# A decoder block on eight cores: attention scores as pairs of 64-row matmuls

**Profile.** How to read it: one execution, slowest core, us unless ns; L and a number is a source line. 1 busy time by engine, 2 the same in 40 slices (tenths; PEclk the granted TensorE clock), 3 DMA queues, 4 the chain that set the end, 5 groups by cost and what they waited for, 6 DMA issues and landing times.

```text
span 1637.4 us, 32736 instructions; the slowest of 8 cores (1625.8 to 1637.4 us)
## 1 busy us (share of the span) xinstructions
PE 1542.8 (94%) x12112; PEld 955.2 (58%) x12112; DVE 627.4 (38%) x1161; ACT 988.0 (60%) x1398; POOL 66.2 (4%) x109
## 2 busy tenths in 40 slices
PE   5899999989999898999999999889999999999999
PEld 2455555568878676777777776644444444444444
DVE  3555555531353442212312334455452151241321
ACT  5777777779999797888798886732141140230220
POOL 0000000000000000000100001001100000000000
PEclk9999999999999999999999999999999999999999
DMA  9446664337464514334642126466480211202002
GB/s 280 131 120 154 144 158 139 104 69 167 100 124 110 124 40 113 95 78 109 175 111 105 40 82 199 140 212 206 132 287 27 90 40 52 95 8 77 27 17 74
DMA packets 65258, 186.45 MB, mean 114 GB/s; under 512 B 23040, under 2 KB 23680, under 8 KB 62720
## 3 DMA queue, kind: packets, MB, share of 16 engines
q1 hardware_dynamic: 60272, 154.86, 30.1%
q0 software_dynamic: 4832, 29.50, 9.9%
HBM read 178.17 MB, written 48.37 MB: 138 GB/s over the span
## 4 chain that ended last, share of the span: by engine, by line
PE 84%; ACT 5%; DMA 3%; issue 3%; DVE 3%; ACTq 0%; SPq 0%; DVEq 0%
PE psum L1411 14%; PE psum L1432 14%; PE psum L1543 13%; PE psum L1534 13%; PE psum L1484 7%; PE psum L1384 5%; PE psum L1514 3%; PE psum L1501 3%; PE psum L1372 3%; DMA arena<-xkv 2%; PE psum L1363 2%; PE psum L1392 2%; PE psum L1467 2%; ACT arena L1036 1%; ACT arena L998 1%
## 5 line engine op out<-in xcount | busy, mean ns | idle before, releaser
L1036 ACT ACTIVATE arena<-psum,arena 128x1024 bf16<-128x1024 f32 (+3 forms) x640 | 603.4, 991 | 105.1 <-PE psum L1411 98.5
L1432 PE MATMUL psum<-arena 128*128 128x129 bf16 x4352 | 352.2, 221 | 10.5 <-DVE arena L1175 7.2
L1411 PE MATMUL psum<-arena 128*128 128x256 bf16 x2176 | 342.7, 273 | 19.5 <-ACT arena L1036 17.6
L1432 PEld LDWEIGHTS psum<-arena 128*128 128x128 bf16 x4352 | 298.7, 98 | 34.5 <-issue 17.4
L1075 ACT ACTIVATE arena<-psum 128x512 f32<-128x512 f32 x128 | 76.2, 597 | 317.5 <-PE psum L1534 306.6
L1411 PEld LDWEIGHTS psum<-arena 128*128 128x128 bf16 x2176 | 197.4, 98 | 120.2 <-issue 39.8
L1534 PE MATMUL psum<-arena 128*128 128x512 bf16 x1024 | 223.6, 379 | 0.0
L1543 PE MATMUL psum<-arena 128*128 128x512 bf16 x1024 | 221.7, 379 | 0.0
L1543 PEld LDWEIGHTS psum<-arena 128*128 128x128 bf16 x1024 | 100.2, 98 | 120.8
L1534 PEld LDWEIGHTS psum<-arena 128*128 128x128 bf16 x1024 | 99.7, 98 | 118.0
L1484 PE MATMUL psum<-arena 128*128 128x512 bf16 x512 | 134.7, 381 | 10.2 <-DMA arena<-wch 6.9
(11 more groups left out here) (90 smaller groups left out, 1180.5 us busy)
## 6 DMA issues: line engine op xcount, KB each, us to landing
arena<-xkv SPq DMA_DIRECT2D x64, 512.0 KB, 5.4
arena<-wch SPq DMA_DIRECT2D x32, 768.0 KB, 5.0
w_b<-w POOLq DMA_DIRECT2D x32, 512.0 KB, 6.8
arena<-w_b SPq DMA_DIRECT2D x32, 512.0 KB, 11.8
arena<-x1s SPq DMA_DIRECT2D x32, 512.0 KB, 4.8
arena<-w_gc SPq DMA_DIRECT2D x16, 512.0 KB, 6.3
arena<-xkv SPq DMA_DIRECT2D x32, 256.0 KB, 4.6
x1s<-arena POOLq DMA_DIRECT2D x32, 256.0 KB, 4.5
```

The source lines that it names most:

```text
L1036: e.activation(out=PT[pt][:, c0:1024], in_=psum[:, 1024 * sp + c0:1024 * (sp + 1)], func=AF.Exp, scale=SCALE, bias=biasv[:, bc:bc + 1]).th ...
L1411: mm = e.matmul(bank(2 * sp + i // 2)[:, 256 * (i % 2):256 * (i % 2) + 256], lhsT=KTg[g][:, tl["h"], tl["r"] * 128:(tl["r"] + 1) * 128], r ...
L1432: mm = e.matmul(bank(4 + a // 3)[:, 129 * (a % 3):129 * (a % 3) + 129], lhsT=pt[:, a * 128:(a + 1) * 128], rhs=Vg[g][:, tl["r"], h * VS:h ...
```

**Timings so far.**

| | us |
|---|---|
| median of the runs | 1636.17 |
| profiled execution, its own time | 1638.92 |
| its span on the slowest core | 1637.4 |
| TensorE busy (matmuls) | 1542.8 (94%) |
| ScalarE busy | 988.0 (60%) |
| VectorE busy | 627.4 (38%) |
| share of TensorE in the chain that ended last | 84% |

**Computes.**

```python
h = rmsnorm(x, norm1_g)
u, q, k, v, gl = split(h @ w_in)              # pool input, q, k, v, gate logits
ya = causal_multiscale_pool(u, pool_w, pool_scale) @ w_branch_a
q = rmsnorm(q.reshape(B, S, 4, 2, 64), q_norm_g)
k = rmsnorm(k.reshape(B, S, 4, 2, 64), k_norm_g)
# per block of 128 queries:
s = einsum('bqhcd,bkhcd->bhcqk', q, k) / 8 - slopes * dist      # c = 0, 1
p = softmax(where(causal, s, -inf))
a = p[:, :, 0] - lam * p[:, :, 1]
o = einsum('bhqk,bkhv->bqhv', a, v)
yb = (rmsnorm(o, subln_g) * (1 - lambda_init)) @ w_branch_b
g = sigmoid(gl + gate_b)                      # two gates
x = x + (g[0] * ya + g[1] * yb) @ w_out
x = x + square(relu(rmsnorm(x, norm2_g) @ w_ff1)) @ w_ff2
```

**Change tried.** The scores of a query block are two matmuls of 64 rows, one for each map, with the keys and queries of that map's half of the partitions, 128 columns each, into two different banks. The padded queries and the copies that fill them are gone; loads that waited for them wait for the score matmuls, and one small load moves behind the attention. The scores lie as (map, query block) where they lay as (query block, map), so the exponential of a tile with fewer than four query blocks reads and writes two pieces. The budget of side matmuls in the second slot (s = 2) is 3 where it was 2, and the planner's clock counts 180 ns for each query block of a tile where it counted 223.

```diff
@@ projections
-                if g == NG - 1 and i == 5:
-                    put("zero_qz")
-                if g == NG - 1 and i == 6:
-                    put("qz", 0)
@@ attention
-            if idx + 1 < 16:
-                at(STARTS[idx] + 3, lambda idx=idx: put("qz", idx + 1))
...
-        at(STARTS[15] + 2, lambda: put("g2t_ld"))
...
-        bud = {3: 1, 2: 2, 1: 3, 0: 4}
+        bud = {3: 1, 2: 3, 1: 3, 0: 4}
...
-            self.pe_ns += 223 * (4 - TILES[i]["i0"])
+            self.pe_ns += 180 * (4 - TILES[i]["i0"])
@@ rest
         self.load_hT(0)
+        put("g2t_ld")
@@ loads (four of this kind)
-                        w.wait_ge("qz", 8)
+                        w.wait_ge("qk", ENDS[3] + 1)
@@ ScalarE
-                    c0 = 256 * tl["i0"]
+                    c0 = 128 * tl["i0"]
...
-                    e.activation(out=PT[pt][:, c0:1024], in_=psum[:, 1024 * sp + c0:1024 * (sp + 1)], func=AF.Exp, scale=SCALE,
-                                 bias=biasv[:, bc:bc + 1]).then_inc(S["exp"], 1)
+                    scores, probs = psum[:, 1024 * sp:1024 * (sp + 1)], PT[pt]
+                    if c0:
+                        scores = scores.rearrange("p (c t) -> p c t", c=2)[:, :, c0:512]
+                        probs = probs.rearrange("p (c t) -> p c t", c=2)[:, :, c0:512]
+                    e.activation(out=probs, in_=scores, func=AF.Exp, scale=SCALE, bias=biasv[:, bc:bc + 1]).then_inc(S["exp"], 1)
@@ VectorE
-                elif kind == "zero_qz":
...
-                elif kind == "qz":
...
-                    for c in range(2):
-                        pr = slice(64 * c, 64 * c + 64)
-                        e.tensor_copy(out=Qz[k][pr, :, 128 * c:128 * c + 128],
-                                      in_=QT[s][pr, h, :].rearrange("p (i t) -> p i t", t=128)).then_inc(S["qz"], 1)
@@ TensorE, scores
-                    w.wait_ge("qz", 4 + 2 * idx)
+                    r0 = tl["r"] * 128
                     for i in range(tl["i0"], 4):
                         g = 4 * tl["s"] + i - tl["d"]
-                        mm = e.matmul(bank(2 * sp + i // 2)[:, 256 * (i % 2):256 * (i % 2) + 256],
-                                      lhsT=KTg[g][:, tl["h"], tl["r"] * 128:(tl["r"] + 1) * 128], rhs=Qz[idx % 2][:, i, :],
-                                      start=True, stop=True)
+                        for c in range(2):
+                            pr = slice(64 * c, 64 * c + 64)
+                            mm = e.matmul(bank(2 * sp + c)[:, 128 * i:128 * i + 128], lhsT=KTg[g][pr, tl["h"], r0:r0 + 128],
+                                          rhs=QT[tl["s"]][pr, tl["h"], i * 128:i * 128 + 128], start=True, stop=True)
                     mm.then_inc(S["qk"], 1)
@@ TensorE, values
-                            mm = e.matmul(bank(4 + a // 3)[:, 129 * (a % 3):129 * (a % 3) + 129], lhsT=pt[:, a * 128:(a + 1) * 128],
+                            mm = e.matmul(bank(4 + a // 3)[:, 129 * (a % 3):129 * (a % 3) + 129], lhsT=pt[:, (c * 4 + i) * 128:(c * 4 + i + 1) * 128],
```

More of the change, by code:

```diff
@@ L591 @@
     "actwarm", "rsq", "rln", "rex", "ksq", "kln", "kex", "cv_act", "lamx", "exp", "gate_ev", "u_act", "pm_act", "n2a", "relu",
-    "dvewarm", "const", "cv_dve", "scale", "nbev", "vev", "ones", "kn", "lamv", "neg", "qz", "tri", "oev", "he", "onev", "fold",
+    "dvewarm", "const", "cv_dve", "scale", "nbev", "vev", "ones", "kn", "lamv", "neg", "tri", "oev", "he", "onev", "fold",
     "halo_ev", "u_dve", "pm_dve", "dq", "gbh", "br_ev", "mrg", "out_ev", "n2m", "n2s", "n2ev", "aTv", "ffo",
@@ L698, in build_nc @@
         subgv = view(T0 + 69632, [128], F32)
-        Qz = [view(T0 + 45184 + 2048 * i, [4, 256], BF16) for i in range(2)]
         onT = view(T0, [2, 4 * 512], BF16)
@@ L874, in _ @@
                     else:
-                        w.wait_ge("qz", 16)
+                        w.wait_ge("qk", ENDS[7] + 1)
                     e.dma_start(out=xr[k], in_=xkv[g * 512:g * 512 + 128, hf * 512:(hf + 1) * 512]).then_inc(S[f"lxr{k}"], 16)
@@ L895, in _ @@
                 elif kind == "g2t_ld":
-                    w.wait_ge("qz", 32)
+                    w.wait_ge("qk", NT)
                     e.dma_start(out=g2t, in_=g2b).then_inc(S["ld_g2t"], 16)
@@ L906, in _ @@
                     if i == 0 and blk < 2:
-                        w.wait_ge("qz", 24)
+                        w.wait_ge("qk", ENDS[11] + 1)
                         if blk == 1:
@@ L1147, in _ @@
                     e.memset(mhalf, -0.5).then_inc(S["neg"], 1)
-                elif kind == "zero_qz":
-                    w.wait_ge("scale", n_b)
-                    for k in range(2):
-                        e.memset(Qz[k], 0.0).then_inc(S["qz"], 1)
-                elif kind == "qz":
[L1153 to L1158, removed]
-                    for c in range(2):
-                        pr = slice(64 * c, 64 * c + 64)
-                        e.tensor_copy(out=Qz[k][pr, :, 128 * c:128 * c + 128],
-                                      in_=QT[s][pr, h, :].rearrange("p (i t) -> p i t", t=128)).then_inc(S["qz"], 1)
                 elif kind == "tri":
```

**Estimate beforehand.** ScalarE was taken to pace the first attention slot, TensorE the second, and side work to bound the fourth. Gains of 35 us in the attention, some given back (15 us of moved side matmuls), net 20 us: 1615 us, range 1594 to 1650.

**After the run.** About level: a run takes 0.47% more time than it did.

The changed kernel takes 1.0047 times the time of the kernel before (95% interval 1.0034 to 1.006): half a per cent slower. In four of its 8 runs the cores of one die showed a granted clock of 0.84 to 0.93, so the ratio compares the other runs alone (1641.33 to 1647.06 us; the plain median of all 8 is 1696.87 us).

A forecast was written before the change was run, and what follows sets the result against it.

The forecast's parts named there:

- 0.2 us saved on TensorE in every full tile: Attention score matmuls: pairs on both array halves save 0.2 us a full tile, some 110 us over 2176 score matmuls.
- If both halves of the array stream at once, four pairs cost about 0.22 us: Scores of a full tile: four pairs of 128 columns take about 0.22 us where four matmuls of 256 took 0.44.
- the way in which the time ends on the other side: Half/full row switches drain the array: two drains a tile lose 0.33 us, about 1685 us; slower by over 2%: 0.14.
- The 35 us gained inside the attention: Attention's four slots: gains of some 4, some 13, about 9 and 8 to 10 us, together 35 us.
- most of the 0.2 us being lost to ScalarE: Attention: ScalarE keeps all its exponentials, so most of some 110 us saved on TensorE does not reach the end.
- 13 us for the whole slot: Second attention slot: a 160 us stretch shrinks to about 146 at 95% ScalarE, the whole slot gaining some 13 us.
- The 15 us given back by the planner's pace: Third slot: some 70 side matmuls of 0.216 us, 15 us, move behind the attention, where TensorE is full.

**Why the prediction was wrong.**

Forecast were 1615 us, 1.3% faster, from 0.2 us saved on TensorE in every full tile (a tile with all four query blocks); the kernel became 0.47% slower. Two things brought that about.

The main cause, why nothing is gained: a group of 64-row matmuls between 128-row matmuls costs TensorE a fixed 0.21 us a tile, 0.10 on the way in and 0.11 on the way out, and the pairs (two 64-row matmuls at once, one on each half of the array) save only 0.054 us a query block (0.055 us a pair where the 128-row matmul took 0.109). For a full tile of four blocks that is nothing: with two side matmuls it takes 1.32 us before and after. For the 192 tiles with three, two or one block it is a loss, 0.05 us by the timeline for three blocks (1.58 against 1.53 us). With pairs in those tiles alone, on top of the planner's new budget and pace, the kernel lost 0.65%, some 10.6 us, at nearly the same clock (0.995 to 0.997, without the pairs 0.996 to 0.999).

Why it ends slower, and not level: the granted clock of TensorE. With the change the core at a clock of 0.996 took 1623.1 us and the slowest, at 0.984, 1645.5; before, the cores took 1625.8 to 1637.4 us at 0.995 to 0.999. At equal clock the change would be some 6 us faster than the kernel before (an estimate from a line through the spans and clocks of all cores), and the planner's new budget and pace alone give that.

- "If both halves of the array stream at once, four pairs cost about 0.22 us": this was the step that failed. They do stream at once: with every pair issued twice, the score part grew from 0.33 to 0.55 us, 0.055 us a pair. But what a full tile pays for its scores is 0.43 us, borders included, as before. The sum had the border only in its last sentence, as the way in which the time ends on the other side, at 0.33 us a tile from the length of one matmul; it is 0.21, and it belonged in the likeliest case, priced against the smallest tiles too. The Trainium skill, "TensorEngine Tiling (Array Packing)", section Key Properties, says that changing the tiling mode, not just the tile, drains TensorE; it gives no price. The trace agrees in place: 0.21 us a tile for a change there and back, and none between the two halves. The runs show a fixed cost at the borders; they do not show by themselves that it is a drain. A rival that no run separates from it: at both borders the weight load of the first matmul starts 0.01 us or less ahead of it, where it started 0.22 and 0.11 us ahead before, and one load takes 95 to 99 ns, so a load that is no longer hidden would be as large as each border.
- The 35 us gained inside the attention, most of the 0.2 us being lost to ScalarE: the attention ended 11 us earlier on the slowest core, and not because of the scores. With the new scores and the planner as it was it ended 7 us later than before, with the old scores and the planner's new budget and pace 31 us earlier. The sum was also uneven: in the second slot it reads 14 us saved in a stretch of 160 us, and counts 13 us for the whole slot, which lasts some 239 us (612.4 to 851.7); no row says why.
- The 15 us given back by the planner's pace, as side matmuls move behind the attention: right in size. The program issues 72 side matmuls fewer ahead of the end of the attention, 16 us, and what follows took 19 us longer. Wrong was to count it as a loss: the new budget and pace alone made the kernel 0.44% faster (ratio 0.9956).
- The granted clock was not in the prediction at all. With pairs in full tiles alone, on top of the planner's new budget and pace, the kernel lost 0.46%, while cores of the same execution differed by 19 us, 1616.2 us at a clock of 0.997 and 1635.0 at 0.988. The core at 0.997 was 9 us faster than the core of the same number with the old scores (1625.2 us, also at 0.997, on another chip). So the loss of the full tiles comes from TensorE falling to its lower level, 1.2 instead of 2.4 GHz, in some stretches: with the change the granted clock was 0.91 between 360 and 400 us, where it was 1.00 before, and TensorE was busy 33.4 us of these 40 where it was busy 39.9. With every pair issued twice, which gives TensorE more to do, the mean clock was 0.994 to 0.999. That speaks for the smaller work as the reason of the fall; it is one run, and it does not prove it.

The parts add up within their intervals: planner -0.44%, pairs in full tiles +0.46%, pairs in partial tiles +0.65% make +0.67%, measured are +0.47%; planner -0.44% and new scores with the planner as it was +0.94% make +0.50%. Open are what the fixed cost at the borders consists of, why the new budget and pace shorten the attention by more than the 16 us that they move, and where a core that keeps its clock gains with pairs in full tiles alone (9 us between these two cores, some 5 by the line through all cores).

**What to carry to other kernels.**

Before half-row matmuls are put between full-row ones, price the two borders (0.21 us here) against what the pairs of one group save (0.054 us a pair of 128 columns): below four pairs it is a loss here, and larger groups are needed before it is a gain. Larger groups must not make TensorE wait in order for a bank that is still being read: with the scores of two tiles issued in a row, such waits cost more than the saved border (ratio 1.0247). Look at the granted clock of every core after work is taken off TensorE: here it fell from 0.995 or more before to as little as 0.984, and with eight cores the unluckiest one sets the time.

**What the runs showed of the hardware.**

- Two 64-row matmuls of 128 columns on the two halves of the array, into different banks, take 0.055 us together. One group of them costs 0.10 us on the way in, behind the last full-row matmul, and 0.11 us on the way out, ahead of the next one; the way out is the same for 8, 12 or 16 matmuls.
- At both borders the weight load of the first matmul starts 0.01 us or less ahead of it; between groups of full-row matmuls it started 0.11 and 0.22 us ahead.
- The granted clock fell by different amounts on the cores of one execution (means of 0.984 to 0.996 over the span with the change), though all run the same program; where it was 0.50, a tile with one side matmul took 1.95 us instead of 1.11.
